# Regrouping the products of the gated-linear-attention chunks by row count, and moving the scores behind them, on eight Trainium2 cores

## The chip, the cores and the metric

The kernel runs on all 8 NeuronCores of one Trainium2 chip. Each core has five engines that run their own instruction streams and meet only through semaphores: TensorE (matmuls; its weight loads are shown apart as PEld), VectorE (DVE), ScalarE (ACT), GpSimd (POOL) and SyncE (SP, which only issues DMAs here). The metric is the device time of one execution, in microseconds, of the slowest core.

Each core computes two of the batch's 16 sequences, independently of the others.

## The reference

One decoder layer with two branches. `x` is (16, 2048, 1024). The branch that the change touches is the gated linear attention (GLA): 4 heads, key width 64, value width 128.

```python
def gla_chunked(q, k, v, g):
    qc = to_chunks(q) * (dk ** -0.5)
    kc = to_chunks(k)
    vc = to_chunks(v)
    bc = jnp.cumsum(to_chunks(g), axis=3)
    def step(state, inp):
        qi, ki, vi, bi = inp
        o_inter = jnp.einsum('bhcd,bhde->bhce', qi * jnp.exp(bi), state)
        diff = bi[:, :, :, None, :] - bi[:, :, None, :, :]
        decay = jnp.exp(jnp.where(causal[None, None, :, :, None], diff, -jnp.inf))
        attn = jnp.einsum('bhid,bhjd,bhijd->bhij', qi, ki, decay)
        o = o_inter + jnp.einsum('bhij,bhje->bhie', attn, vi)
        b_last = bi[:, :, -1:, :]
        k_dec = ki * jnp.exp(b_last - bi)
        state = (state * jnp.exp(b_last[:, :, 0, :])[..., None]
                 + jnp.einsum('bhcd,bhce->bhde', k_dec, vi))
        return state, o
```

Around it, per token: RMS norm of x and one wide projection; latent attention (MLA) in the other branch; an RMS norm of each GLA head's output and a SiLU gate; a merge of both branches by sigmoid gates; an output projection, a gated per-layer embedding and a last RMS norm.

## The kernel before

The program has three passes, one behind the other on every engine. `pass_M` (up to about 672 us) does the attention branch and stores the normed, transposed x. `pass_G` (about 672 to 957 us) does the GLA branch. `pass_P` merges both and computes the rest.

`pass_G` works in units of 512 tokens, 8 per core, numbered u = 0 to 7; units alternate between the two sequences, so that a state is needed again only a unit later. It uses chunks of 128 tokens, four to a unit, numbered n = 0 to 31. Unit u's projections run beside the chunks of unit u - 1: the loop goes over u = 0 to 8 and, in it, t = 0 to 3, with n = 4(u - 1) + t. `WINDOWS` says which projections each t has: LG, V0, V1, V2 at t = 0, then V3, Q0, Q1, then K0, K1, G0, then G1, G2, G3. LG is the two small products of the decay gate (L828), a V is eight products on L837, a Q, K or G eight on L839; each fills one of PSUM banks 0 to 2, taken in turn (`take`), and waits until the bank's last reader is done. ScalarE evacuates LG (Exp, Ln), V and G (SiLU); VectorE scans the decay (L1049) and evacuates Q into `qt` (L1056) and K into `kt` (L1072). With u = 8 there are no projections left, and pieces of the merge of `pass_P` (`opening`: eight products on L1226 and four on L1233 each time) run in their place.

A chunk on TensorE has five parts:

- `scores(n)`, L851: four products k q, one a head, with 64 rows of contraction, into banks 3 and 4. Even heads lie in partitions 0 to 63, odd ones in 64 to 127. VectorE then multiplies by the mask into `AT` (L1078).
- `turn_k(n)`, L859: two transposes of `kt`, which VectorE copies to `ktok` (L1086).
- `outputs(n)`, L874 and L875: for each head a 128-row product of `AT` and `vs`, and a 64-row product of `qt` and the state `Sb`, added to it in bank 5 or 6. It waits for AT, v, Sb and twice for the banks. ScalarE squares the result (L1012), VectorE sums (L1108), POOL adds epsilon and takes the power -0.5 (L968, L970), VectorE scales (`on`, L1114).
- `states(n)`, L884: four products of `ktok` and `vs` with 64 output columns, into bank 7. VectorE adds them to the state `Tf` (L1100), ScalarE makes the bf16 copy `Sb` (L1019).
- `turn_o(n)`, L893: four transposes of `on`, issued one chunk later; VectorE multiplies them by the gate (L1123).

The order of each engine's work is written out by hand and every wait stands in program order. In one step of the loop VectorE does mask(n), the first evacuations, the copy of ktok, the next evacuation, Tf, the sum, the gate product of chunk n - 1, the norm, and the last evacuation of the step (Q1 at t = 1). SyncE and POOL issue the DMAs of the stage; none of them is near the change.

Of the kernel before, what the change touches and what calls it, by code (L numbers as in the profile page):

```python
# [36 lines left out]
def _program(known):  # L37
# [39 lines left out]
    def last(eng, *names):  # L77

        for n in names:
            eng.wait_ge(signals[n].sem, 1 if known is None else known[1][n])  # L80
# [5 lines left out]
    with top:  # L86
        uid = [0]

        def sb(stack, name, shape, dt):
            uid[0] += 1  # L90
            return stack.enter_context(nc.sbuf_tensor("%s_%d" % (name, uid[0]), list(shape), dt))
# [8 lines left out]
        ps = [big[:, b, :] for b in range(8)]  # L100
# [635 lines left out]
        def pass_G(wreg, pre, hu_first, g_early):  # L736
# [6 lines left out]
            with contextlib.ExitStack() as st_:  # L743
# [4 lines left out]
                vs = [sb(st_, "vs%d" % i, [128, 4, 512], BF16) for i in range(2)]  # L748
# [8 lines left out]
                AT = [sb(st_, "AT%d" % i, [128, 4, 128], BF16) for i in range(2)]  # L757
# [28 lines left out]
                def state_before(n):  # L786

                    u, t = n // 4, n % 4
                    if t:
                        return n - 1  # L790
                    return 4 * (u - 2) + 3 if u >= 2 else None

                def half(h):
                    return slice(128 * (h // 2), 128 * (h // 2) + 128)

                def place(h):

                    return 2 * (h % 2) + h // 2

                def lanes(h):  # L800
                    return slice(64 * (h % 2), 64 * (h % 2) + 64)

                def tensor(pe, opening):
# [4 lines left out]
                    def hold(b, *until):  # L808
                        for sem, v in free[b]:
                            pe.wait_ge(sem, v)  # L810
                        free[b] = list(until)

                    def take(name, *until):
                        b = rot[0] % banks[0]
                        rot[0] += 1
                        hold(b, *until)
                        bank[name] = b
                        return b

                    def unit(u, w):  # L820
                        kind, c = w
                        hT = hTs[u % 2]
                        if kind == "LG":
                            if u:
                                pe.wait_ge(*l_in[u % 2].at(u))
                            for p in range(2):
                                o = take((u, "LG", p), e_neg.at(u, p))
                                pe.matmul(ps[o][:], lhsT=wg17[0:17, 128 * p:128 * p + 128], rhs=gkl[u % 2][0:17, :],  # L828
                                          start=True, stop=True).then_inc(*proj_ps.mark(u, "LG", p))
                            if u:  # L830
                                pe.wait_ge(*h_in[u % 2].at(u))
                            return
                        o = take((u, w), {"Q": q_out, "K": k_out, "V": v_out, "G": gate}[kind].at(u, c))
                        col = COL[kind] + 128 * c
                        for k in range(8):
                            if kind == "V":
                                ins = pe.matmul(ps[o][:], lhsT=hT[:, k, 128 * c:128 * c + 128], rhs=wG[:, k, 512:1024], start=k == 0, stop=k == 7)  # L837
                            else:
                                ins = pe.matmul(ps[o][:], lhsT=wG[:, k, col:col + 128], rhs=hT[:, k, :], start=k == 0, stop=k == 7)  # L839
                        ins.then_inc(*proj_ps.mark(u, *w))  # L840

                    def scores(n):
                        u, t = n // 4, n % 4
                        cols = slice(128 * t, 128 * t + 128)
                        if t == 0:
                            pe.wait_ge(*q_out.at(u, 1))
                            pe.wait_ge(*k_out.at(u, 1))
                        hold(3, a_out.at(n))
                        hold(4, a_out.at(n))
                        for h in range(4):  # L850
                            ins = pe.matmul(ps[3 + h % 2][:, half(h)], lhsT=kt[u % 2][lanes(h), h // 2, cols], rhs=qt[u % 2][lanes(h), h // 2, cols],  # L851
                                            start=True, stop=True)
                        ins.then_inc(*a_ps.mark(n))
# [8 lines left out]
                    def outputs(n):  # L862
                        u, t = n // 4, n % 4
                        cols = slice(128 * t, 128 * t + 128)
                        pe.wait_ge(*a_out.at(n))
                        pe.wait_ge(*v_out.at(u, t))
                        if state_before(n) is not None:
                            pe.wait_ge(*s_bf.at(state_before(n)))
                        else:
                            pe.wait_ge(*zeroed.at("Sb", u % 2))  # L870
                        hold(5, o_n.at(n))
                        hold(6, o_n.at(n))
                        for h in range(4):
                            pe.matmul(ps[5 + h % 2][:, half(h)], lhsT=AT[n % 2][:, place(h), :], rhs=vs[u % 2][:, t, 128 * h:128 * h + 128], start=True, stop=False)  # L874
                            ins = pe.matmul(ps[5 + h % 2][:, half(h)], lhsT=qt[u % 2][lanes(h), h // 2, cols], rhs=Sb[u % 2][lanes(h), h // 2, :],  # L875
                                            start=False, stop=True)
                        ins.then_inc(*o_ps.mark(n))

                    def states(n):
                        u, t = n // 4, n % 4  # L880
                        pe.wait_ge(*k_tok.at(n))
                        hold(7, s_new.at(n))
                        for h in range(4):
                            ins = pe.matmul(ps[7][lanes(h), half(h)], lhsT=ktok[n % 2][:, 64 * h:64 * h + 64],  # L884
                                            rhs=vs[u % 2][:, t, 128 * h:128 * h + 128], start=True, stop=True)
                        ins.then_inc(*s_ps.mark(n))

                    def turn_o(n):
                        pe.wait_ge(*o_n.at(n))
                        o = take(("o", n), ub_done.at(n))  # L890
                        tp = ps[o].bitcast(BF16)
                        for h in range(4):
                            ins = pe.transpose(out=tp[:, 128 * h:128 * h + 128], in_=on[n % 2][:, place(h), :], identity=ident[:])  # L893
                        ins.then_inc(*o_turn.mark(n))

                    last(pe, "M_prob", "M_h0_in", "M_g0_in", "M_in_wG0", "M_in_wG1", "M_in_wG2")
                    for u in range(9):
                        for t in range(4):
                            todo = WINDOWS[t] if u < 8 else []
                            n = 4 * (u - 1) + t  # L900
                            if n == 0:
                                last(pe, "M_den_ln", "M_o_cp")
                            if u:
                                scores(n)
                            if u == 8:
                                if t == 0:
                                    banks[0] = 1
                                    hold(1)
                                    hold(2)
                                opening(pe, t, 0)  # L910
                            for w in todo[:-2]:
                                unit(u, w)
                            if u:
                                turn_k(n)
                            if todo:
                                unit(u, todo[-2])
                            if u:
                                outputs(n)
                                states(n)
                                if u == 8:  # L920
                                    opening(pe, t, 1)
                                if n:
                                    turn_o(n - 1)
                            if todo:
                                unit(u, todo[-1])
                    turn_o(31)

                def sync(sp):
# [112 lines left out]
                def vector(dve, opening):  # L1041
# [92 lines left out]
                    for u in range(9):  # L1134
                        for t in range(4):
# [26 lines left out]
                            for w in todo[-1:]:  # L1162
                                after(u, w)
                    finish(31)
                return tensor, sync, gpsimd, scalar, vector


# [595 lines left out]
```

## Time and profile before

| | |
|---|---|
| median of 2 runs | 1573.43 us (1570.22 to 1576.63) |
| the profiled execution | 1565.42 us |
| its span, slowest core (core 5) | 1563.9 us; the eight cores 1557.5 to 1563.9 |
| mean granted TensorE clock of the cores | 0.966 to 0.971 |
| busy, of the span | PE 88%, DVE 54%, ACT 53%, POOL 27% |
| the chain that ended last | PE 72%, DVE 8%, issue 8%, ACT 7% |

A product's duration in the trace is longer than the time until the next one may start, since products are pipelined: the start-to-start distances tell what it costs. In a timeline row the first number is the start in us from the beginning of the span, the second the time from the first start to the last end of the row's instructions, and "[0.53 <-DVE qt L1056]" means that the engine was idle for 0.53 us and that the VectorE instruction of that line ended last before it went on. Tile names are the program's, and `128*128 128x512` is the weights' and the moving operand's shape; `64*128` are weights of 64 rows.

### The profile page before, as it was taken

The page shows a single profiled execution, that of the slowest core. Times are in us where ns is not written, and L with a number is a line of the kernel's source. Part 1 is how long each engine was busy: PE and PEld are TensorE (multiplying, and loading weights), DVE is VectorE, ACT ScalarE, POOL GpSimd, SP SyncE. Part 2 cuts the span into 40 slices and gives each one's busy share as a digit, 9 for nine tenths or more (in the row PEclk, how much of TensorE's full clock was granted, in tenths as well). Part 3 has the DMA queues.
Part 4 walks back from the last instruction along what each step waited for, and adds up shares of the span by engine and source line. Part 5 has one row for each costly group of instructions (what it writes and reads, how often), then busy time and mean ns, then how long its engine had stood idle before and what let it go on. Part 6 is the DMA issues. An engine that isn't in the chain of part 4 may idle for free.

```text
span 1563.9 us, 25581 instructions; the slowest of 8 cores (1557.5 to 1563.9 us)
## 1 busy us (share of the span) xinstructions
PE 1384.0 (88%) x7240; PEld 645.5 (41%) x7240; DVE 839.5 (54%) x1170; ACT 829.6 (53%) x1185; POOL 427.9 (27%) x570
## 2 busy tenths in 40 slices
PE   3687788889777888999999999999999999999994
PEld 1243343434333433344444444444444444444441
DVE  5766655544766543035555654455555555555555
ACT  2265677878556678965455532344344444443443
POOL 2114222302243122121111112333333333333322
PEclk9788999999999999999999999999999999999997
DMA  9532212111220107069711103313131323231311
GB/s 189 111 124 65 68 56 65 57 58 28 95 65 15 48 14 129 11 128 180 170 42 42 51 18 110 127 58 112 58 112 58 111 72 125 64 108 58 100 32 54
DMA packets 45828, 124.71 MB, mean 80 GB/s; under 512 B 5743, under 2 KB 21376, under 8 KB 42624
## 3 DMA queue, kind: packets, MB, share of 16 engines
q1 hardware_dynamic: 27872, 98.98, 19.9%
q0 software_dynamic: 17824, 24.10, 9.7%
q8 instruction: 67, 1.10, 0.3%
q14 instruction: 65, 0.53, 0.1%
HBM read 105.08 MB, written 35.78 MB: 90 GB/s over the span
## 4 chain that ended last, share of the span: by engine, by line
PE 72%; DVE 8%; issue 8%; ACT 7%; POOL 2%; DMA 1%; DVEq 0%; ACTq 0%; SPq 0%; POOLq 0%
PE ps L1226 14%; PE ps L1233 7%; PE ps L412 7%; PE ps L1348 7%; PE ps L394 7%; PE ps L1374 6%; PE ps L304 6%; PE ps L839 6%; PE ps L837 2%; PE ps L1365 2%; ACT pT L613 1%; PE ps L352 1%; PE ps L875 1%; PE ps L1356 1%; PE ps L874 1%
## 5 line engine op out<-in xcount | busy, mean ns | idle before, releaser
L613 ACT ACTIVATE pT<-ps 128x1024 bf16<-128x1024 f32 (+1 forms) x320 | 279.5, 891 | 123.5 <-PE ps L397 56.3
L394 PE MATMUL ps<-qT,kT 96*128 96x512 bf16 (+3 forms) x640 | 187.7, 363 | 22.7 <-ACT pT L613 22.3
L412 PE MATMUL ps<-pT,V 128*128 128x512 bf16 (+3 forms) x640 | 183.5, 364 | 23.5 <-ACT dn L602 15.5
L304 PE MATMUL ps<-hT,wreg 128*128 128x512 bf16 (+1 forms) x640 | 162.8, 390 | 15.6 <-DVE hT L663 10.0
L512 POOL TENSOR_TENSOR dn<-dn,sg 128x512 f32<-128x512 f32 x32 | 39.7, 1241 | 314.9 <-ACT dn L605 298.4
L839 PE MATMUL ps<-hTG,wreg 128*128 128x512 bf16 x512 | 119.9, 379 | 2.8 <-DVE qt L1056 2.8
L1226 PE MATMUL ps<-hu,wP 128*128 128x512 bf16 x512 | 121.0, 379 | 1.6 <-issue 1.6
L1226 PE MATMUL ps<-wreg,wP 128*128 128x512 bf16 x512 | 121.0, 379 | 0.0
L1374 PE MATMUL ps<-wpg,x1nT 128*128 128x512 bf16 x512 | 115.7, 379 | 2.8 <-ACT x1nT L1524 2.8
L1252 ACT ACTIVATE sa<-ps 128x512 bf16<-128x512 f32 x112 | 66.3, 592 | 91.7 <-DVE t L1259 52.1
L394 PEld LDWEIGHTS ps<-qT,kT 96*128 96x128 bf16 x640 | 64.5, 101 | 102.1 <-issue 59.0
L304 PEld LDWEIGHTS ps<-hT,wreg 128*128 128x128 bf16 (+1 forms) x640 | 63.3, 102 | 88.0 <-issue 28.8
L412 PEld LDWEIGHTS ps<-pT,V 128*128 128x128 bf16 x640 | 59.2, 101 | 87.9 <-issue 47.8
L1456 POOL TENSOR_TENSOR stP<-stP,powc 128x1 f32<-128x1 f32 x64 | 32.4, 506 | 223.0 <-ACT junkP L1538 205.3
L1531 ACT ACTIVATE sig<-ps,stP 128x1024 f32<-128x1024 f32 x32 | 35.6, 1113 | 108.3 <-PE ps L1374 108.3
L1259 DVE TENSOR_TENSOR t<-ps,sa 128x512 bf16<-128x512 f32 x112 | 74.4, 685 | 29.6 <-PE ps L1233 27.9
L1599 DVE SCALAR_TENSOR_TENSOR et<-ps,stP,gple_bc 128x1024 f32<-128x1024 f32 x32 | 41.1, 1284 | 80.4 <-POOL stP L1458 80.4
L1374 PEld LDWEIGHTS ps<-wpg,x1nT 128*128 128x128 bf16 x512 | 50.0, 98 | 63.1 <-issue 3.1
L1538 ACT ACTIVATE junkP<-xtP 128x1024 bf16<-128x1024 f32 x28 | 29.6, 1057 | 86.1 <-DVE xtP L1609 86.1
L1226 PEld LDWEIGHTS ps<-wreg,wP 128*128 128x128 bf16 x512 | 50.1, 98 | 60.4 <-issue 0.2
L1226 PEld LDWEIGHTS ps<-hu,wP 128*128 128x128 bf16 x512 | 49.4, 98 | 60.7 <-issue 2.0
L671 DVE COPY low<-ps 128x512 f32<-128x512 f32 x72 | 49.2, 689 | 45.1 <-PE ps L304 44.5
(191 smaller groups left out, 2497.3 us busy)
## 6 DMA issues: line engine op xcount, KB each, us to landing
xtP<-x SPq DMA_DIRECT2D x28, 512.0 KB, 4.4
out<-xtP SPq DMA_DIRECT2D x28, 512.0 KB, 3.0
xt<-x SPq DMA_DIRECT2D x16, 512.0 KB, 3.8
hTG<-x SPq DMA_DIRECT2D x16, 512.0 KB, 4.6
hu<-hT SPq DMA_DIRECT2D x8, 1024.0 KB, 4.5
hTG<-hu SPq DMA_DIRECT2D x8, 1024.0 KB, 6.3
hu<-hu SPq DMA_DIRECT2D x4, 2048.0 KB, 11.8
wreg<-hu SPq DMA_DIRECT2D x4, 2048.0 KB, 11.4
```

What stands on the lines that cost most here:

```text
L304: ins = pe.matmul(ps[o][0:width, :], lhsT=w[:, k, col:col + width], rhs=hT[:, k, :], start=k == 0, stop=k == 7)
L394: ins = pe.matmul(ps[o][:, c0:512], lhsT=kT[0:96, 2 * i + hh, T * 128:(T + 1) * 128], rhs=qT[b % 2][0:96, 2 * i + hh, c0:512], start=True, ...
L412: ins = pe.matmul(ps[4 + hh][:, c0:512], lhsT=V[:, T, i, hh:hh + 2, :].rearrange("p a d -> p (a d)"), rhs=pT[f % 3][:, hh, c0:512], start= ...
L613: act.activation(out=pT[f % 3][:, :, c0:512], in_=big[:, score_bank(f):score_bank(f) + 2, c0:512], func=AF.Exp, scale=SCALE).then_inc(*pro ...
L671: dve.tensor_copy(out=low[:, low_slot(u), :], in_=ps[bank[b, u]][:]).then_inc(*proj_cp.mark(b, *u))
L839: ins = pe.matmul(ps[o][:], lhsT=wG[:, k, col:col + 128], rhs=hT[:, k, :], start=k == 0, stop=k == 7)
L1226: ins = pe.matmul(ps[b][:], lhsT=wP[:, k, w * 1024 + m * 128:w * 1024 + (m + 1) * 128], rhs=hus[g % 2][:, k, :], start=k == 0, stop=k == 7)
L1233: ins = pe.matmul(ps[b][:], lhsT=(wml, wgl_)[w][:, c, m * 128:(m + 1) * 128], rhs=hus[g % 2][:, 8 + 4 * w + c, :], start=c == 0, stop=c == 3)
L1252: act.activation(out=gate_at(g, m, w), in_=ps[bank["mrg", g, m, w]][:], func=AF.Sigmoid).then_inc(*gated.mark(g, m, w))
L1259: dve.tensor_tensor(out=prod_at(g, m, w), in0=ps[bank["y", g, m, w]][:], in1=gate_at(g, m, w), op=ALU.mult).then_inc(*prod.mark(g, m, w))
L1348: ins = pe.matmul(ps[b + half][:], lhsT=mgs[g % 2][:, m, cs], rhs=wo[:, m, half * 512:(half + 1) * 512], start=m == 0, stop=m == 7)
L1374: ins = pe.matmul(ps[pg_bank(n) + half][:], lhsT=x1nT[n % 2][:, c, :], rhs=wpg[:, c, half * 512:(half + 1) * 512], start=c == 0, stop=c == 7)
```

## The change

In `outputs`, the four 128-row products of the heads come first and the four 64-row products behind them. The `start` flag is now set only on the first product in each of the two banks. In the loop, the scores of chunk n + 1 come directly behind the outputs of chunk n and ahead of its states; scores(0) comes at the end of unit 0's step.

```diff
                         for h in range(4):
-                            pe.matmul(ps[5 + h % 2][:, half(h)], lhsT=AT[n % 2][:, place(h), :], rhs=vs[u % 2][:, t, 128 * h:128 * h + 128], start=True, stop=False)
+                            pe.matmul(ps[5 + h % 2][:, half(h)], lhsT=AT[n % 2][:, place(h), :], rhs=vs[u % 2][:, t, 128 * h:128 * h + 128], start=h < 2, stop=False)
+                        for h in range(4):
                             ins = pe.matmul(ps[5 + h % 2][:, half(h)], lhsT=qt[u % 2][lanes(h), h // 2, cols], rhs=Sb[u % 2][lanes(h), h // 2, :],
-                                            start=False, stop=True)
+                                            start=False, stop=h >= 2)
                         ins.then_inc(*o_ps.mark(n))
...
-                            if n == 0:
-                                last(pe, "M_den_ln", "M_o_cp")
-                            if u:
-                                scores(n)
...
                             if u:
                                 outputs(n)
+                                if n + 1 < 32:
+                                    scores(n + 1)
                                 states(n)
...
                             if todo:
                                 unit(u, todo[-1])
+                            if n == -1:
+                                last(pe, "M_den_ln", "M_o_cp")
+                                scores(0)
```

Only TensorE's stream changes its order. Here it is at the second chunk of a unit (t = 1), before: the last head's two products of the outputs, the states, the transposes of the chunk before, Q1, the scores of the next chunk, K0, the transposes of k, K1.

```order
L874 MATMUL ps<-vs_52,AT_66 128x128
L875 MATMUL ps<-Sb_75,qt_56 128x128
L884 MATMUL ps<-vs_52,ktok_68 64x128 x4
L893 MATMUL ps<-ident,on_70 128x128 x4
L839 MATMUL ps<-hTG_9,wreg 128x512 x8
L851 MATMUL ps<-qt_56,kt_58 128x128 x4
L839 MATMUL ps<-hTG_9,wreg 128x512 x8
L859 MATMUL ps<-ident,kt_58 128x128 x2
L839 MATMUL ps<-hTG_9,wreg 128x512 x8
```

And the same place in the changed kernel, from the start of the outputs:

```order
L874 MATMUL ps<-vs_52,AT_66 128x128 x4
L876 MATMUL ps<-Sb_75,qt_56 128x128 x4
L851 MATMUL ps<-qt_56,kt_58 128x128 x4
L885 MATMUL ps<-vs_52,ktok_68 64x128 x4
L894 MATMUL ps<-ident,on_70 128x128 x4
L839 MATMUL ps<-hTG_9,wreg 128x512 x16
L859 MATMUL ps<-ident,kt_58 128x128 x2
L839 MATMUL ps<-hTG_9,wreg 128x512 x8
```

The scores stand in front of the states, and Q1 and K0 follow each other (x16). The lines behind L875 have moved by one or more.

At the border of two units TensorE's stream before is this: the transposes, G3, the scores of the next unit's first chunk, LG, V0, the transposes of k, V1.

```order
L893 MATMUL ps<-ident,on_70 128x128 x4
L839 MATMUL ps<-hTG_49,wreg 128x512 x8
L851 MATMUL ps<-qt_56,kt_58 128x128 x4
L828 MATMUL ps<-gkl_8,wg_7 128x512 x2
L837 MATMUL ps<-wreg,hTG_9 128x512 x8
L859 MATMUL ps<-ident,kt_58 128x128 x2
L837 MATMUL ps<-wreg,hTG_9 128x512 x8
```

The same border in the changed kernel, from the last chunk's outputs on:

```order
L874 MATMUL ps<-vs_51,AT_66 128x128 x4
L876 MATMUL ps<-Sb_74,qt_55 128x128 x4
L851 MATMUL ps<-qt_56,kt_58 128x128 x4
L885 MATMUL ps<-vs_51,ktok_68 64x128 x4
L894 MATMUL ps<-ident,on_70 128x128 x4
L839 MATMUL ps<-hTG_49,wreg 128x512 x8
L828 MATMUL ps<-gkl_8,wg_7 128x512 x2
L837 MATMUL ps<-wreg,hTG_9 128x512 x8
L859 MATMUL ps<-ident,kt_58 128x128 x2
```

The scores of the next unit (qt_56, kt_58) have gone ahead of the states and of G3, and LG follows G3 directly.

In the last four chunks, before: the end of the outputs of chunk 29, its states, a piece of the merge, transposes, the scores of chunk 30, another piece.

```order
L875 MATMUL ps<-Sb_75,qt_56 128x128
L884 MATMUL ps<-vs_52,ktok_68 64x128 x4
L1226 MATMUL ps<-hu_47,wP 128x512 x8
L1233 MATMUL ps<-hu_47,wglb 128x512 x4
L893 MATMUL ps<-ident,on_70 128x128 x4
L851 MATMUL ps<-qt_56,kt_58 128x128 x4
L1226 MATMUL ps<-hu_47,wP 128x512 x8
L1233 MATMUL ps<-hu_47,wml 128x512 x4
L859 MATMUL ps<-ident,kt_58 128x128 x2
```

And after:

```order
L876 MATMUL ps<-Sb_75,qt_56 128x128 x4
L851 MATMUL ps<-qt_56,kt_58 128x128 x4
L885 MATMUL ps<-vs_52,ktok_68 64x128 x4
L1228 MATMUL ps<-hu_47,wP 128x512 x8
L1235 MATMUL ps<-hu_47,wglb 128x512 x4
L894 MATMUL ps<-ident,on_70 128x128 x4
L1228 MATMUL ps<-hu_47,wP 128x512 x8
L1235 MATMUL ps<-hu_47,wml 128x512 x4
L859 MATMUL ps<-ident,kt_58 128x128 x2
```

The scores have gone from behind the transposes of `on` to directly behind the outputs.

## Rows read from the trace of the kernel before

**Rows 1.** Windows: stretch, length, TensorE busy (instructions), granted clock, DMA share, GB/s

```profile
606.30:609.50 3.20, 3.20 (x9) 0.50 1.07 140
672.00:922.00 250.00, 236.72 (x1401) 1.00 0.45 97
957.00:1510.00 553.00, 550.74 (x2763) 1.00 0.29 91
```

**Rows 2.** Timeline, second chunk of a unit: from the outputs to K1

```profile
803.70 0.22 PE L874 MATMUL ps<-vs,AT 128*128 128x128 bf16 x1
803.85 0.23 PE L875 MATMUL ps<-Sb,qt 64*128 64x128 bf16 x1
...
804.97 0.30 PE L884 MATMUL ps<-vs,ktok 128*64 128x128 bf16 x4
...
805.20 0.40 PE L893 MATMUL ps<-ident,on 128*128 128x128 bf16 x4
...
805.43 1.89 PE L839 MATMUL ps<-hTG,wreg 128*128 128x512 bf16 x8
805.52 0.73 DVE L1100 SCALAR_TENSOR_TENSOR Tf<-Tf,el,ps 128x128 f32<-128x128 f32 x2 [0.71 <-PE ps L884]
...
807.26 0.28 PE L851 MATMUL ps<-qt,kt 64*128 64x128 bf16 x4
807.40 1.01 POOL L970 TENSOR_TENSOR stG<-stG,powg 128x4 f32<-128x4 f32 x1
807.48 1.90 PE L839 MATMUL ps<-hTG,wreg 128*128 128x512 bf16 x8
808.58 0.69 DVE L1114 TENSOR_TENSOR on<-ps,stG 128x512 bf16<-128x512 f32 x1 [1.07 <-POOL stG L970]
809.19 0.68 DVE L1056 SCALAR_TENSOR_TENSOR qt<-ps,eb 128x512 bf16<-128x512 f32 x1
809.21 0.28 PE L859 MATMUL ps<-ident,kt 128*128 128x128 bf16 x2
...
810.01 1.89 PE L839 MATMUL ps<-hTG,wreg 128*128 128x512 bf16 x8 [0.53 <-DVE qt L1056]
```

**Rows 3.** Timeline, third chunk of the unit: G0's gate and the start of G2

```profile
815.50 1.28 ACT L1006 ACT_TABLE_LOAD   x1 [0.55 <-PE ps L839]
...
816.80 0.60 ACT L1006 ACTIVATE sgg<-ps 128x512 bf16<-128x512 f32 x1
...
817.25 0.27 PE L859 MATMUL ps<-ident,kt 128*128 128x128 bf16 x2
817.54 1.89 PE L839 MATMUL ps<-hTG,wreg 128*128 128x512 bf16 x8
```

**Rows 4.** Timeline, first chunk of a unit: LG and gate to the states, next LG

```profile
790.48 0.60 PE L828 MATMUL ps<-gkl,wg 17*128 17x512 bf16 x2
790.48 0.60 ACT L1006 ACTIVATE sgg<-ps 128x512 bf16<-128x512 f32 x1 [0.56 <-PE ps L839]
791.10 1.28 ACT L982 ACT_TABLE_LOAD   x1
...
797.05 0.27 DVE L1086 COPY ktok<-ps 128x256 bf16<-128x256 bf16 x1
797.57 0.30 PE L884 MATMUL ps<-vs,ktok 128*64 128x128 bf16 x4 [0.89 <-DVE ktok L1086]
...
823.04 0.60 PE L828 MATMUL ps<-gkl,wg 17*128 17x512 bf16 x2
```

**Rows 5.** Timeline, chunk 29: the mask and the first product of the outputs

```profile
932.44 0.68 DVE L1078 TENSOR_TENSOR AT<-ps,tri 128x512 bf16<-128x512 f32 x1
...
933.69 0.22 PE L874 MATMUL ps<-vs,AT 128*128 128x128 bf16 x1 [0.41 <-issue]
```

**Rows 6.** Lines, 672 to 957 us: busy us, mean ns, idle before

```profile
L874 PEld LDWEIGHTS ps<-vs,AT 128*128 128x128 bf16 x128 | 12.3, 96 | 11.5 <-issue 2.0
```

**Rows 7.** Timeline, early in the last pass: a wait of TensorE

```profile
979.77 0.59 PE L1348 MATMUL ps<-wo,wreg 128*128 128x512 bf16 x2 [2.26 <-POOL wreg L1266]
```

## The prediction, made before the changed kernel ran

> **What bounds the kernel now.** I read the windows table first. Over the stage that the change touches, 672 to 922 us, TensorE is busy 236.7 of 250 us at the full granted clock, so this stage is paid for by TensorE's instructions and by a few short waits between them [rows 1]. I then read the timeline of one unit, the four 128-token chunks between 790 and 823 us, engine by engine, and asked at each gap of TensorE which wait ends last. Four readings matter.
>
> First, the outputs. The eight products of one chunk begin at 803.70 and the states' products behind them at 804.97, so they hold TensorE for 1.27 us [rows 2]. A 128-row product and the 64-row one behind it start 0.15 us apart (803.70, 803.85). Four 128-row transposes take only 805.20 to 805.43, that is 0.06 us each [rows 2]. So 0.10 us of each step is not streaming: it is paid at each change between 128-row and 64-row products.
>
> Second, the scores. Eight projection products take 1.73 us (807.48 to 809.21), but from 805.43 to the scores at 807.26 it is 1.83: again 0.10 for the change. The scores hold 0.22 us more, and their row of four lasts 0.28 where one 64-row product lasts 0.23 (L875): the four start within 0.06 us, so two run side by side, the second two 0.06 behind [rows 2]. From the last of them to the next product it is 0.22 - 0.06 = 0.16 us, again with a change in it.
>
> Third, TensorE does not run through. K1's projection starts at 810.01, though the transposes of k ahead of it began at 809.21 and take 0.11; the wait is for VectorE, whose chain began with the states: Tf, POOL's power, the norm, then qt [rows 2]. G2 waits 0.17 us behind the transposes of 817.25, for G0's gate, which had a table load ahead of it [rows 3].
>
> Fourth, in the first chunk of each unit the states' products start at 797.57 after 0.89 us of idling for ktok. That chain starts with G3's gate (790.48) and runs through a table load, Exp, Ln and two scans, and TensorE's own work in it is shorter [rows 4].
>
> **The change, part by part.** Call X the start of a chunk's outputs.
>
> *The regrouped block.* Four 128-row products: the last starts at X + 3 x 0.06 = 0.17. The first 64-row one follows 0.15 later, 0.32. Then come four pairs (two of outputs, two of the next chunk's scores), 0.06 apart: 0.50. The states follow 0.16 behind the last: X + 0.66 against X + 1.27 now. That saves 0.61, and the scores' old place gives back 0.10 + 0.22 = 0.32. Together it is 0.93 us of TensorE per chunk.
>
> *What each chunk of a unit keeps.* Waits that are measured from a fixed event swallow their part.
>
> - Chunk 0. Everything from G3's end to the states (790.48 to 797.57) is set by the ACT and DVE chain [rows 4]. Neither the scores that leave from ahead of LG, nor the shorter outputs, move the states' start. TensorE idles 0.93 us longer on the way. But the scores of chunk 1 are now done inside that wait, and their old place behind V2 gives 0.32. Kept: 0.32.
> - Chunk 1. X to states shortens by 0.61, and with the states the whole chain Tf, power, norm, qt comes 0.61 earlier; it has no other start (VectorE idled before Tf, and the squares, which follow the outputs, are early). K1 comes 0.61 earlier. The 0.32 of chunk 2's scores, which stood between Q1 and K0, are lost: TensorE waits 1.0 us there where it waited 0.69 (809.21 + 0.11 to 810.01). Kept: 0.61.
> - Chunk 2. Again 0.61 up to G0. The scores between G0 and G1 go, but G2 stays at G0's end plus table load plus gate [rows 3], so their 0.32 turns into waiting. Kept: 0.61.
> - Chunk 3. 0.61 up to G3; the 0.32 behind it is the one that chunk 0 loses. Kept: 0.61.
>
> Per unit 0.32 + 3 x 0.61 = 2.15 us, and seven units run projections beside chunks: 15.1 us.
>
> *The last four chunks* run beside the next pass's opening. Their outputs wait for the mask (AT ends at 932.44 + 0.68 = 933.12, the outputs start at 933.69), and the mask follows from the states before it. So the scores' place gives nothing, and the shorter block would give 0.61 [rows 5]. Here TensorE's queue has no lead: it takes 0.57 us to pass the five waits ahead of the outputs once the mask is done, 0.11 each. The scores' two waits and the states' two now stand inside the block and may show, at most 0.45 us. I take 0.3 us kept for chunks 29 and 30, whose block has both, 0.5 for chunk 31, which has no scores behind it, and 0 for chunk 28, which waits for ktok as chunk 0 does. Sum 1.1 us, between -0.2 and 1.8.
>
> *Added waits.* The scores of the next unit now wait for its qt and kt ahead of chunk 3's states; both were written during chunk 2 (kt follows K1, which started at 810.01), and the place comes after 819, so nothing waits. The mask of a chunk comes behind the norm of the one before on VectorE, as it did. No DMA, VectorE, ScalarE or POOL instruction moves.
>
> *Sum.* 15.1 + 1.1 = 16.2 us. Behind this stage TensorE is busy 550.7 of 553 us, with no wait for the earlier stage's timing, so what is won stays won [rows 1]. The profiled execution took 1565.4 us and would take 1549.2. It was 8 us quicker than the median of the two other runs, 1573.4; from the median the forecast is **1557.2 us**, 1.0% less.
>
> **Rivals.**
>
> *A. All of it is kept.* 31 or 32 chunks at 0.93 is 29 us: 1544. This needs the three waits of a unit to shrink with TensorE's work. Against it: each of them hangs on a gate, scan or norm whose chain starts at a fixed TensorE event [rows 2 to 4].
>
> *B. The weight loads show.* A 128-row load takes 96 ns [rows 6]. If four 128-row products in a row had to wait for theirs, each would take 0.06 + 0.10, the block would be 4 x 0.16 + 0.10 + 3 x 0.06 + 0.16 = 1.08, and only 0.19 would be won on it: 3 x 0.19 + 0.32 = 0.89 per unit, 6 us in all, 1567. Against it: four transposes with four different weights start 0.06 us apart [rows 2]. The Trainium skill says, in "TensorE: Matmul & The Clock Gate", Part 3 (The mechanism), that a weight load overlaps running products only when its row group differs, which would make rival B the outcome. This trace disagrees with it: the four transposes all use the 128 rows and take 0.23 us together.
>
> *C. Nothing is kept.* If the 0.15 us between a 128-row and a 64-row product on the same PSUM place were the price of adding onto a result just written, not of the change of rows, or if another chain took over in chunks 1 to 3, the time would stay within 3 us of 1573. Against the first: scores pay 0.10 too, and they add onto nothing. Against the second: in chunk 3 I find no wait at all.
>
> *D. Slower: the clock.* TensorE's idle time in a unit's first chunk grows from 0.89 to about 1.5 us behind the outputs, with more of it ahead of V1. In the attention stage the granted clock was 0.50 for 3.2 us [rows 1]. If it fell so for twice as long, 6.4 us, once per unit, seven times 3.2 us would be lost, 22 against 16 won: 1580. The side changes at 2.3 us lost per unit. Against it: from 957 to 1510 us the clock stays 1.00, though TensorE stood still for 2.26 us before 979.77 [rows 7].
>
> **How the numbers follow.** The forecast (a saving of 12 to 20 us) has 0.70, A 0.07, B 0.08, C 0.09, D 0.04; the 0.02 left is for something unseen. What a measurement can tell here is about 2%, some 31 us; even A stays inside it. The likeliest case alone spans 1553 to 1561, and the baseline itself moves: the runs shown go from 1570.2 to 1576.6, the profiled one was at 1565.4, and a low baseline puts the same saving at 1549. From the bottom of that to B and part of C the range is 1548 to 1568. Faster by over 2%: 0.02 (A on a low baseline). Slower by over 2%: 0.01. Within: 0.97.
>
> **What the profile of the changed kernel would show.** The outputs' eight products and the scores would take about 0.5 us from first to last start, the states 0.66 behind the first; if the four 128-row products start 0.16 apart, B is right. K1's wait would be about 1.0 us, ktok's wait about 1.5 us in each unit and G2's about 0.5; if those stay at 0.7, 0.9 and 0.2, A is. From one LG to the next, 32.5 us now (790.48 to 823.04 [rows 4]), it would be 30.4. A granted clock under 1.00 between 672 and 957 us would show D. I would be wrong most easily in the chains: one that starts at the outputs or scores and not at the states moves differently, and each 0.3 us in a unit is 2 us in the sum.

## The result and the profile after

The changed kernel takes 1559.4 us (median of 11 runs) against 1574.7 (10 runs of the kernel before on the same chips). The ratio is 0.9913, 95% interval 0.9893 to 0.9932: 13.7 us less, between 10.7 and 16.8. The forecast was 16.2 us less and 1557.2 us. In some executions, before and after the change, the cores of a die drop to a lower clock and need about 20 to 200 us more; the ratios leave those executions out, the medians do not.

The slowest core of the profiled execution (1561.2 us) is core 0. Its timeline at the second chunk of a unit and at the third, one unit later than the places of [rows 2] and [rows 3]:

```profile
836.58 0.39 PE L874 MATMUL ps<-vs,AT 128*128 128x128 bf16 x4
836.90 0.29 PE L876 MATMUL ps<-Sb,qt 64*128 64x128 bf16 x4
...
837.02 0.28 PE L851 MATMUL ps<-qt,kt 64*128 64x128 bf16 x4
837.23 0.30 PE L885 MATMUL ps<-vs,ktok 128*64 128x128 bf16 x4
...
837.70 3.62 PE L839 MATMUL ps<-hTG,wreg 128*128 128x512 bf16 x16
837.78 0.60 DVE L1102 SCALAR_TENSOR_TENSOR Tf<-Tf,el,ps 128x128 f32<-128x128 f32 x2
...
841.15 0.28 PE L859 MATMUL ps<-ident,kt 128*128 128x128 bf16 x2
841.31 0.68 DVE L1058 SCALAR_TENSOR_TENSOR qt<-ps,eb 128x512 bf16<-128x512 f32 x1
```

```profile
842.14 1.89 PE L839 MATMUL ps<-hTG,wreg 128*128 128x512 bf16 x8 [0.72 <-DVE qt L1058]
843.96 0.38 PE L874 MATMUL ps<-vs,AT 128*128 128x128 bf16 x4
...
848.53 0.28 PE L859 MATMUL ps<-ident,kt 128*128 128x128 bf16 x2
849.13 1.89 PE L839 MATMUL ps<-hTG,wreg 128*128 128x512 bf16 x8 [0.33 <-ACT sgg L1008]
```

The outputs begin at 836.58, the states (now L885) at 837.23: 0.65 us, where it was 1.27. The four 128-row products start within 0.17 us. G2 now starts 0.49 us behind the two transposes of k (848.53 + 0.11 to 849.13), where it was 0.17. K1 starts 0.88 us behind them (841.15 + 0.11 to 842.14); in this unit it was 0.56 before. In the unit of [rows 2] itself, where it was 0.69, it is now 1.01 (810.83 + 0.11 to 811.95):

```profile
810.83 0.27 PE L859 MATMUL ps<-ident,kt 128*128 128x128 bf16 x2
811.95 1.89 PE L839 MATMUL ps<-hTG,wreg 128*128 128x512 bf16 x8 [0.85 <-DVE qt L1058]
```

The first chunk's states wait for ktok, as in [rows 4], but for longer:

```profile
829.03 0.28 PE L851 MATMUL ps<-qt,kt 64*128 64x128 bf16 x4
830.82 0.30 PE L885 MATMUL ps<-vs,ktok 128*64 128x128 bf16 x4 [1.51 <-DVE ktok L1088]
```

How long the whole stage takes can be read from the first and the last LG product (L828). These are the lines of before and after, from the view of one source line (count, duration in ns, first and last start):

```profile
L828 PE MATMUL ps<-gkl,wg x16: 371/374/384, 672.2 to 888.1; 17*128 17x512 bf16 x16
```

```profile
L828 PE MATMUL ps<-gkl,wg x16: 371/373/385, 681.8 to 884.2; 17*128 17x512 bf16 x16
```

From the first to the last LG it is 215.9 us before and 202.4 after. The first unit has no chunks beside it and is the same, so the 13.5 us fall on six units: 2.24 each. From LG to LG a unit took 32.33 us on the mean and takes 30.09, on every core, to 0.01 us. Below I call this figure the **unit time** and give for each kernel the line it comes from; a unit saves a sixth of what the stretch loses. The first start shows something else: the stage began at 681.8 us on this core and at 665.0 on core 7 of the same execution, because the attention stage ahead of it, which the change leaves alone, ended at different times. The slowest core is usually one that came late to this stage. Single executions therefore scatter by more than many of the effects below, and I read the unit time first and the run time second.

A stretch of 60 us around the start of the last pass does not fit the forecast. Here is core 0 before, and the same stretch after in two parts:

```profile
940.00:1000.00 60.00, 54.66 (x285) 1.00 0.44 136
```

```profile
940.00:960.00 20.00, 16.98 (x86) 0.91 0.29 96
960.00:1000.00 40.00, 37.74 (x177) 0.96 0.45 155
```

The granted clock was 1.00 and is 0.91 and 0.96. On cores 0, 1, 4, 5 and 6 it falls to 0.50 twice in this part, for 3.4 us each time; on cores 2, 3 and 7 it does not. The first fall on core 0:

```profile
949.90:953.30 3.40, 3.40 (x10) 1.22 (x9) 0.14 (x1) 0.60 (x1) 0.00 (x0) 0.50 0.38 154
```

The five need 856.2 to 856.4 us from the second unit's LG to their end, the three 852.9 to 853.2. Before it was 869.9 to 870.3 on all eight, with no fall in these places. So the change saves 17.0 us where the clock stays up here, and 13.8 where it falls.

There is one more place of this kind, close to the end of the kernel and just behind the stretch that [rows 1] covers. The kernel before, core 5:

```profile
1513.33 0.27 PE L1335 MATMUL ps<-ident,wreg 128*128 128x128 bf16 x2 [2.94 <-DVE wreg L1577]
```

```profile
1514.20:1517.50 3.30, 3.30 (x15) 0.50 0.39 159
```

This fall comes on all eight cores before and on all eight after, so it is no part of the difference. It matters when other kernels are compared, since some do not have it.

### The profile page after: what moved, and what is told of

Same layout as the page of the kernel before. It is cut to its first block, busy times and chain, and to the rows that moved or that the text cites. A ratio compares the mean times of both kernels' runs of the same rounds, so it can differ in the third digit from the quotient of the medians.

```text
span 1559.7 us, 25581 instructions; the slowest of 8 cores (1539.9 to 1559.7 us)
## 1 busy us (share of the span) xinstructions
PE 1363.7 (87%) x7240; PEld 638.9 (41%) x7240; DVE 841.3 (54%) x1170; ACT 827.7 (53%) x1185; POOL 426.7 (27%) x570
## 4 chain that ended last, share of the span: by engine, by line
PE 72%; ACT 8%; DVE 7%; issue 7%; DMA 3%; POOL 2%; DVEq 0%; ACTq 0%; SPq 0%; POOLq 0%
PE ps L1228 14%; PE ps L1235 7%; PE ps L1350 7%; PE ps L412 7%; PE ps L394 7%; PE ps L1376 6%; PE ps L839 6%; PE ps L304 6%; DMA wreg<-w_kr 2%; PE ps L837 2%; PE ps L1367 2%; ACT pT L613 1%; PE ps L352 1%; PE ps L1358 1%; PE ps L366 1%
## 5 line engine op out<-in xcount | busy, mean ns | idle before, releaser
L304 PE MATMUL ps<-hT,wreg 128*128 128x512 bf16 (+1 forms) x640 | 167.6, 399 | 20.4 <-DMA wreg<-w_kr 8.6
```

The lines of the kernel that those rows point to most:

```text
L304: ins = pe.matmul(ps[o][0:width, :], lhsT=w[:, k, col:col + width], rhs=hT[:, k, :], start=k == 0, stop=k == 7)
```

## The experiments

All start from the changed kernel. Run times are medians of several executions, ratios are to the kernel before, measured beside it.

**The grouping alone**, with the scores at their old place:

```diff
+                            if n == 0:
+                                last(pe, "M_den_ln", "M_o_cp")
+                            if u:
+                                scores(n)
...
                                 outputs(n)
-                                if n + 1 < 32:
-                                    scores(n + 1)
                                 states(n)
...
-                            if n == -1:
-                                last(pe, "M_den_ln", "M_o_cp")
-                                scores(0)
```

> The outputs regrouped as in the changed kernel, the scores left at their old place. Theory of the prediction (only the states' start in chunks 1 to 3 counts, the scores' place is swallowed by waits): the states follow the first output product after 0.165 + 0.152 + 0.067 + 0.157 = 0.54 us instead of 1.27, so 3 x 0.73 = 2.2 us a unit; from LG to LG 32.33 becomes 30.1 us, the same as in the changed kernel (30.09), and the time is about 1559 to 1561 us. Rival A (all TensorE time counts): the scores' 0.32 - 0.13 = 0.19 us more in each of 31 chunks, so 6 us slower than the changed kernel, about 1565.

The outputs at the second chunk and K1, and the LG line:

```profile
834.19 0.39 PE L874 MATMUL ps<-vs,AT 128*128 128x128 bf16 x4
834.51 0.29 PE L876 MATMUL ps<-Sb,qt 64*128 64x128 bf16 x4
834.72 0.30 PE L885 MATMUL ps<-vs,ktok 128*64 128x128 bf16 x4
...
838.97 0.28 PE L859 MATMUL ps<-ident,kt 128*128 128x128 bf16 x2
839.64 0.59 PE L839 MATMUL ps<-hTG,wreg 128*128 128x512 bf16 x2 [0.40 <-DVE qt L1057]
```

```profile
L828 PE MATMUL ps<-gkl,wg x16: 371/374/384, 679.0 to 881.7; 17*128 17x512 bf16 x16
```

The block is 0.53 us long and the stretch 202.7: a unit time of 30.12, to 0.03 that of the whole change. 1557.0 us, ratio 0.9884 (0.9853 to 0.9914). Half of the change brings all of its gain in the units. The scores' move saves TensorE 0.20 us per chunk that turn up as waiting: in this place K1 waits 0.56 us before the change, 0.56 here and 0.88 in the changed kernel.

**The scores alone**, the outputs alternating as before:

```diff
                         for h in range(4):
-                            pe.matmul(ps[5 + h % 2][:, half(h)], lhsT=AT[n % 2][:, place(h), :], rhs=vs[u % 2][:, t, 128 * h:128 * h + 128], start=h < 2, stop=False)
-                        for h in range(4):
+                            pe.matmul(ps[5 + h % 2][:, half(h)], lhsT=AT[n % 2][:, place(h), :], rhs=vs[u % 2][:, t, 128 * h:128 * h + 128], start=True, stop=False)
...
-                                            start=False, stop=h >= 2)
+                                            start=False, stop=True)
```

> The outputs alternate as before, only the scores are moved behind them. Theory: the block from the first output product to the states grows from 1.27 to 1.39 us, which costs 0.12 in each of chunks 1 to 3, and only chunk 0 gives 0.32 back: LG to LG 32.33 becomes about 32.4, time as before (within 1 us). Rival A (all TensorE time counts): 0.32 - 0.12 = 0.20 us less in each chunk, LG to LG 31.5, 6 us faster than before.

```profile
L828 PE MATMUL ps<-gkl,wg x16: 371/373/385, 679.3 to 895.0; 17*128 17x512 bf16 x16
```

215.7 us, a unit time of 32.30. 1576.4 us, ratio 1.0005 (0.9984 to 1.0026). The move by itself does nothing, as the sum by waits says and against the sum by TensorE time (6 us). Rival A falls with these two runs.

**Another order inside the outputs**, scores at their old place. `wide(h)` is the 128-row product of a head, `narrow(h)` the 64-row one, and these calls stand in place of the loop over the heads:

```diff
...
+                        wide(0)
+                        wide(1)
+                        narrow(0)
+                        wide(2)
+                        narrow(1)
+                        wide(3)
+                        narrow(2)
+                        ins = narrow(3)
```

> The scores at their old place; the outputs in the order wide 0, wide 1, narrow 0, wide 2, narrow 1, wide 3, narrow 2, narrow 3 (wide: 128 rows, narrow: 64), so that no narrow product adds onto the place that the product just ahead of it has written. If the 0.15 to 0.16 us are the price of changing between 128 and 64 rows: five changes inside, the states start 0.06 + 5 x 0.155 + 0.157 = 1.0 us behind the first product, and LG to LG is 32.33 - 3 x 0.27 = 31.5 us. If they are the price of adding onto a result just written (rival C): every step is 0.06, the states start at about 0.55 us and LG to LG is 30.2.

```profile
836.77 0.28 PE L874 MATMUL ps<-vs,AT 128*128 128x128 bf16 x2
836.98 0.23 PE L876 MATMUL ps<-Sb,qt 64*128 64x128 bf16 x1
837.14 0.23 PE L874 MATMUL ps<-vs,AT 128*128 128x128 bf16 x1
837.30 0.23 PE L876 MATMUL ps<-Sb,qt 64*128 64x128 bf16 x1
837.46 0.23 PE L874 MATMUL ps<-vs,AT 128*128 128x128 bf16 x1
837.62 0.23 PE L876 MATMUL ps<-Sb,qt 64*128 64x128 bf16 x2
837.78 0.30 PE L893 MATMUL ps<-vs,ktok 128*64 128x128 bf16 x4
```

No narrow product adds onto what was written just ahead of it, and still every change of rows takes 0.16 us from start to start, while two of one kind start together or 0.06 apart. The states follow after 1.01 us and the unit time is 31.54 (31.5 expected). The price is that of changing between 128 and 64 rows. There is one execution only, 1563.9 us.

**Scores behind the outputs in the first chunk of a unit only:**

```diff
+                            if n == 0 or (u and (n - 1) % 4 not in [0]):
+                                scores(n)
...
                                 outputs(n)
-                                if n + 1 < 32:
+                                if n % 4 in [0]:
                                     scores(n + 1)
```

> The changed kernel, but only the scores of each unit's second chunk stand behind outputs (those of its first chunk, inside the wait for ktok); the others are at their old place. Theory: chunk 0 keeps its 0.32 us, and in chunks 1 to 3 the block is 0.54 instead of 0.65 us long: LG to LG 30.09 - 3 x 0.11 = 29.8 us, and the time 2 us under the changed kernel. Rival A: scores at the old place in three of four chunks cost 0.19 each, 4 us more than the changed kernel.

```profile
L828 PE MATMUL ps<-gkl,wg x16: 371/374/385, 671.1 to 871.9; 17*128 17x512 bf16 x16
```

200.8 us, a unit time of 29.80: 0.29 less than the changed kernel. In the other chunks the scores inside the block only delay the states, by 0.11 us. 1554.7 us, 0.9886 (0.9849 to 0.9924); the 2 us are visible in the unit time, not in the ratio, whose interval is 12 us wide.

**The copy of ktok ahead of the scans**, on VectorE:

```diff
                                 mask(n)
+                            if 0 < u < 8 and t == 0:
+                                evac_k(n)
                             for w in todo[:-2]:
                                 after(u, w)
...
-                            if u:
+                            if u and not (u < 8 and t == 0):
                                 evac_k(n)
```

> The changed kernel with one move on VectorE: in each unit's first chunk the copy of ktok comes ahead of the two decay scans instead of behind them. Theory: the wait of 1.7 us ahead of the first chunk's states is only for that copy, so the states start up to 1.7 us earlier; Tf must now wait for the scans (it did so before too, with the ktok copy and the states between, about 1.1 us more). From LG to LG 30.09 becomes 28.4 to 29.0 us, 8 to 12 us in all, about 1549 us. Rival: ScalarE's chain (V2's copy, then the two Exp of the decay, which q's evacuation needs) is late next and takes the place of the wait: LG to LG stays above 29.6.

```profile
L828 PE MATMUL ps<-gkl,wg x16: 371/373/385, 678.7 to 872.5; 17*128 17x512 bf16 x16
```

193.8 us, unit time 28.65, 1.44 less. 1545.6 us, 0.9843 (0.9804 to 0.9882). The wait that the change had lengthened was held by the place of one copy of 0.28 us in VectorE's order.

**Q1's evacuation ahead of the norm:**

```diff
                                     finish(n - 1)
+                                if u < 8 and t == 1:
+                                    after(u, ("Q", 1))
                                 norm(n)
...
                             for w in todo[-1:]:
-                                after(u, w)
+                                if not (u and w == ("Q", 1)):
+                                    after(u, w)
```

> The changed kernel with one move on VectorE: in each unit's second chunk Q1 is evacuated ahead of the norm, where VectorE waits for POOL for 1.07 us, instead of behind it. Theory: K1's wait (0.88 us now) is for this evacuation alone and goes; the mask of the next chunk comes as early as before. LG to LG 30.09 becomes 29.2 us, 6 us in all. Rival: the mask or G0's gate is late next and the wait reappears before the outputs or at G2: LG to LG above 29.8.

```profile
L828 PE MATMUL ps<-gkl,wg x16: 371/373/385, 671.3 to 868.5; 17*128 17x512 bf16 x16
```

197.2 us, unit time 29.19, 0.90 less: all of K1's wait. 1548.4 us, 0.9853 (0.9833 to 0.9873).

**Both moves together:**

> The moves of the two runs before together. If the waits are independent their gains add: LG to LG 27.5 to 28.2 us, 13 to 18 us under the changed kernel, about 1543 us. If one chain stands behind both, the gain is that of the larger one.

The first chunk's outputs and states, and the second chunk up to K1:

```profile
841.58 0.39 PE L874 MATMUL ps<-vs,AT 128*128 128x128 bf16 x4
...
842.23 0.30 PE L885 MATMUL ps<-vs,ktok 128*64 128x128 bf16 x4
...
852.62 0.28 PE L859 MATMUL ps<-ident,kt 128*128 128x128 bf16 x2
852.73 0.59 PE L839 MATMUL ps<-hTG,wreg 128*128 128x512 bf16 x2
```

```profile
L828 PE MATMUL ps<-gkl,wg x16: 371/373/385, 676.1 to 864.6; 17*128 17x512 bf16 x16
```

Neither wait is left. 188.5 us, unit time 27.75, 2.34 less than the changed kernel, which is 1.44 + 0.90: the gains add. 1536.7 us, 0.9775 (0.9761 to 0.9789).

**The two long waits filled**, with products whose result nobody reads, here the first place:

```diff
+                    for i in range(9):
+                        pe.matmul(ps[3][:], lhsT=ident[:], rhs=wP[:, 0, 0:512], start=True, stop=True)
                     turn_o(31)
```

> The changed kernel with nine products whose result nobody reads in each of the two places where TensorE stands still for over 2 us early in the last pass (ahead of the last transposes of the attention output, and ahead of the first output projection). In the changed kernel the granted clock fell to 0.50 for 3.4 us behind each of the two places on five of eight cores, and those cores need 643.7 us from the first merge product to the end where the other three need 640.4. Theory (the standing still lets the clock fall): no fall on any core, all cores near 640.5 to 641, the slowest core 1 to 3 us faster. Rival (the falls have another cause, or the products' own time shows): the falls stay, or the stretch is longer by the products' 2 us each.

```profile
938.26 2.11 PE L929 MATMUL ps<-wP,ident 128*128 128x512 bf16 x9
940.77 0.38 PE L894 MATMUL ps<-ident,on 128*128 128x128 bf16 x4 [0.41 <-DVE sgg L1127]
```

```profile
940.00:1000.00 60.00, 58.95 (x286) 1.00 0.51 154
```

TensorE stands still for 0.41 us instead of 2.34, and the clock does not fall in either place on any of the eight cores, each of which needs 852.8 to 853.2 us from the second unit's LG to the end. In the changed kernel's two profiled executions, five and four cores of eight needed 3.2 us more. In the run time this is not resolved: the median is 1559.2 us, the ratio 0.9898 (0.9870 to 0.9926), no different from the changed kernel's 0.9913. Of the four executions behind the ratio three took 1553.2 to 1554.1 us and one 1564.2. The late fall, behind the wait of 2.94 us, stays on all eight cores.

**All together**, with the scores behind the outputs in chunks 0 and 1 of a unit. It was measured on two chips. The first gives its trace alone (unit time 27.56, no fall of the clock in the two filled places), the second a ratio as well:

> The outputs regrouped, both evacuations moved on VectorE, the two waits early in the last pass filled with products nobody reads, and the scores behind the outputs only in chunks 0 and 1 of a unit, where nothing waits any more; behind chunks 2 and 3 they go back to their old place, which G0's gate and the chain from G3 cover. Theory: LG to LG 27.75 of the kernel with both evacuations loses 2 x 0.11: 27.5 us, 1.6 us in all, so 1535 us; no fall of the clock between 700 and 1400 us. Rival (scores cost the same everywhere): two of four at the old place cost 0.19 each, 28.1 us.

> The same kernel as in the run before, on another chip, for a ratio with an interval. In the traced execution of that run LG to LG was 27.56 us and each core needed 833.5 us from the second LG to its end, 3 us less than with both evacuations alone and 36.5 less than before the change; so about 1535 to 1538 us, 0.977 of before.

```profile
L828 PE MATMUL ps<-gkl,wg x16: 371/374/384, 675.8 to 863.1; 17*128 17x512 bf16 x16
```

187.3 us, unit time 27.57 (27.5 expected, 28.1 if the scores' place had counted), and 833.4 to 833.6 us from the second LG to the end on seven cores, 835.1 on the eighth, against 836.5 to 836.7 with both evacuations alone. Of these 3.1 us the units give 0.18 seven times, 1.3. The rest is the clock: with both evacuations alone each core had one fall, behind the first of the two places, and none at the late one; here seven cores have no fall while TensorE works, and the eighth has the late one. The ratio is 0.9778 (0.9750 to 0.9806), level with 0.9775: beyond the two moves on VectorE nothing more is shown in the run time. The changed kernel beside it:

> The changed kernel again, beside the combined one. 856.2 us from the second LG to the end on cores with the two falls of the clock, 853.0 without; how many cores have them is open (five of eight before). The time about 1558 to 1560 us.

It took 1557.9 us, 0.9900 (0.9877 to 0.9924), with the two falls of the clock on four of eight cores and the late one on all eight.

## Why the prediction came out as it did

**The block (right).** 0.65 us from the outputs to the states, 0.66 forecast; the four 128-row products start 0.06 us apart, closer than one load of 96 ns [rows 6], so rival B does not hold: four weight loads into all 128 rows do overlap the products in flight. The Trainium skill's rule beside it in the prediction ("TensorE: Matmul & The Clock Gate", Part 3, The mechanism) would have had them wait; the measurement decides against it.

**What each chunk keeps (right).** The unit of [rows 4] takes 32.56 us before and 30.32 after, 2.24 less where 2.15 was forecast. Between LG and the outputs of chunk 0 the unit grows by 0.22 us, which the scores' old place ahead of LG gives back; chunk 0's wait for ktok is 1.51 us instead of 0.89, as forecast. From its states to the next outputs it takes 0.36 us less (0.32 forecast), and each of the three blocks is 0.62 shorter (0.61). From the states of chunks 1 and 2 to the next outputs nothing changes, 6.77 and 6.25 us before and after: there the scores' old place turned into waiting, as the first two experiments show. K1's wait, 0.69 before, is 1.01 with 1.0 forecast. One reading was not typical, and it did no harm: the chunk of [rows 2] is the only one of 32 in which the two Tf updates took 0.73 us, the others took 0.60 or 0.61, and in most units K1's wait is 0.56 before and 0.88 after. The difference is 0.32 in both cases.

**The last four chunks (mechanism right, size off).** "1.1 us, between -0.2 and 1.8": from the first merge product to the last transposes it is 32.75 us where it was 34.36, so 1.6 kept. Before and after:

```profile
921.93 1.89 PE L1226 MATMUL ps<-hu,wP 128*128 128x512 bf16 x8 [1.56 <-issue]
...
956.29 0.38 PE L893 MATMUL ps<-ident,on 128*128 128x128 bf16 x4 [2.36 <-DVE sgg L1123]
```

```profile
915.98 1.89 PE L1228 MATMUL ps<-hu,wP 128*128 128x512 bf16 x8 [1.74 <-ACT sgg L1008]
...
948.73 0.38 PE L894 MATMUL ps<-ident,on 128*128 128x128 bf16 x4 [2.34 <-DVE sgg L1125]
```

The term that was mis-sized is the 0.3 us of semaphore waits inside the block of chunks 29 and 30. Their blocks take 0.75 and 0.69 us where the units have 0.65, so 0.10 and 0.04 show; chunk 31, with 0.73, kept 0.54 where 0.5 was forecast. Chunk 28 kept nothing, as forecast. Up to the first merge product the seventh unit kept 2.0. The stage saves 13.45 + 2.0 + 1.6 = 17.1 us, against 16.2.

**"So what is won stays won" (wrong).** This is the step that failed. It rested on the granted clock of 1.00 from 957 to 1510 us, and rival D was answered with the wait of 2.26 us ahead of 979.77 that brought no fall. In the changed kernel the same wait, and one of 2.34 us at the end of the GLA stage (2.36 before), are followed by a fall on four or five cores of eight, 1.6 us lost each time. The trace of before held a warning that the prediction did not read: 3 us behind the end of its window, a wait of 2.94 us is followed by a fall on all eight cores. In these two places D's mechanism was real, in the units, where the prediction looked for it, it was not: the shorter waits of the stage, up to 1.8 us in the kernels here, brought no fall on any core, and the two long ones, which the change neither made nor lengthened, did. That takes 3.2 of the 17.0 us on those cores. The measured 13.7 us is what the cores with the falls save, 13.8, but its interval, 10.7 to 16.8, holds the forecast 16.2 as well; how much of the shortfall is the clock and how much the scatter of the slowest core the run times do not tell. Why the two waits went without a fall in the one profiled execution of before and not in those of after stays open.

**Rivals.** A and B are refuted in the unit time. The first half of C is refuted by the other order inside the outputs, its second half by the unit time. The range and the chances were wide enough for the one thing that was missed: that the time came out 2.2 us from the forecast says nothing for the step on the clock.

## What to carry to other kernels

Price a regrouping of TensorE's work in two steps: what it takes off TensorE, then for each wait of the loop from which event that wait is measured. Time removed between that event and the wait is given back; time removed ahead of the event is kept. And where the other engine's order holds the wait, look there: two evacuations moved on VectorE took 16.5 us more off the stretch from the second LG to the end (853.0 to 836.5 us, each with one fall of the clock), about as much as the whole change. Before two stretches are compared to within 2 us, count the falls of the clock in each: every one costs 1.6 us.

## What the runs showed of the hardware

A change between 128-row and 64-row products costs 0.10 us in either direction (0.15 to 0.16 from start to start where 0.06 is usual), whatever the product adds onto. The Trainium skill says in "TensorEngine Tiling (Array Packing)", Key Properties, that changing the tiling mode drains TensorE. The 0.10 us per change measured here agree with that; the drain itself stands in no row.

A wait of 2.3 us of TensorE can be without effect on the clock or be followed by 3.4 us at 0.50, on cores that run the same program side by side. How many working stretches at 0.50 a core had behind these two places, and behind the wait of 2.94 us near the end, differs from kernel to kernel:

| kernel | two places early in the last pass | late place |
|---|---|---|
| before | none on all 8 | all 8 |
| changed, two executions | both on 5 and on 4, none on the others | all 8 |
| grouping alone; other order; Q1's move; both moves | first one only, on all 8 | none |
| scores alone | both on 7, first one on 1 | the same 7 |
| scores in the first chunk only | first one only, on all 8 | all 8 |
| ktok's move | both on 3, none on 5 | all 8 |
| waits filled | none on all 8 | all 8 |
| all together, two executions | none on all 8 | 1 of 8 each |

With the two waits filled, in three executions, there is no fall in these places on any of 24 cores; of the ten executions with the waits left as they are, nine have falls on three to eight cores. So the standing still is shown to be needed for these falls, and it is not enough: what else decides is open. Waits of up to 1.8 us in this stage were never followed by one.
